# Group norms of z: sums with tokens on partitions, root and reciprocal on four columns, spread over the partitions by TensorE

## The chip, the core and the metric

The kernel runs on one core of a Trainium2 chip. The metric is the device time of one execution in microseconds, a median over runs.

## What is computed

A model block (a Mamba-like mixer with a convolution branch, a hierarchical mixture of 64 experts with two of them per token) is followed by two attention layers, for 512 tokens of width 1024, all in fp32. What matters here is the gated group norm in the mixer:

```python
y = y.reshape(bsz, seq, D_INNER) * jax.nn.silu(z)          # D_INNER = 2048, z = n @ w_in[:, 2048:4096]
gs = D_INNER // SSM_GROUPS                                 # 4 groups of 512 channels
y = _rmsnorm(y.reshape(bsz, seq, SSM_GROUPS, gs), ssm_norm_g.reshape(SSM_GROUPS, gs))
y_ssm = y.reshape(bsz, seq, D_INNER) @ w_ssm_out
# _rmsnorm: y * rsqrt(mean(y * y) + 1e-6) * g
```

So for each token and each group of 512 channels one factor, the reciprocal root of a mean of squares, multiplies 512 channels.

## The kernel before

Everything lies in SBUF with channels on partitions and the 512 tokens in the free dimension. Weights stream through a ring of three 2 MB slots, loaded from SP's queue in the order of a table; a slot is loaded again once the products that read it are done. Each engine has its own program, written out by hand in the order in which it is to run, and engines wait for each other by counting semaphores only. Line numbers are those of the profile.

The stage of the change follows the scan. TensorE makes the 16 chunks of z (128 channels each, eight products of 128x512) into PSUM banks 0 to 2 in turn (loop over c in KI, from L2314), each once the SiLU of three chunks before has emptied its bank. A product of fp32 appears as two records in the profile, so a chunk is 16 records. ScalarE (from L2511) takes the SiLU of chunk c (L2516), then, once VectorE has multiplied, the square of chunk c-1 (L2521) into three buffers ZQ. GpSimd adds the four squares of a group (L2080, L2084) into ZACC; each group of 512 channels is four chunks. TensorE's group_sum (L2309) multiplies ZACC by a 128x128 block of ones, which leaves the sum over 128 partitions on every partition, 512 columns wide. ScalarE's root (L2436) takes the square root of that into the shared tile RSTD, between two table loads, since the SiLU and the root have different tables.

VectorE spends the stage on the convolution of the other branch: 248 filter taps of some 0.66 us (L2784, L2788), two channel chunks in alternation. From tap 132 on, z_step(c) (L2756) is called after every eighth tap: it multiplies the scan's output XS by the SiLU of chunk c (L2759). At c = 7, 11, 15 and 19 it then calls rstd (L2609), a reciprocal on RSTD's 512 columns (L2612), and scales the four chunks of group 0, 1, 2 or 3 by RSTD and the gain (scaled, L2616); norm_done (L2619) lets ScalarE write RSTD again. The last tap comes after step 14, and the steps from 15 on follow each other.

After z, TensorE makes four gate chunks (L2334 on), with the sum of group 3 in front of the third, and then the output products that read the scaled XS (L2345 on):

```python
if c % 4 == 2 and c > 4:                 # L2322, in TensorE's loop over the chunks of z
    if c // 4 >= 3:
        pe.wait_ge(S("rstd_root"), 1 + c // 4 - 2)
    group_sum(c // 4 - 1)
```

Later the same programs go on with the convolution branch, the mixing products, the router and the expert loop, whose weights are loaded by SP once TensorE's counts allow it.

Of the kernel before, what the change touches and what calls it, by code (L numbers as in the profile page):

```python
# [92 lines left out]
def build(nc, a, out):  # L93

    ctx = ExitStack()
    with ctx:
# [56 lines left out]
        NEB, NEB_TAIL = 8, 5  # L153

# [19 lines left out]
        SPARE = sb("SPARE", 4)  # L174
        CVT, VBT = (ap.rearrange("p (q k t) -> p q k t", q=4, k=4) for ap in (S0[:, 4096:8192], S1[:, 0:4096]))
# [149 lines left out]
        def expert_landed(eng, b, j, m):  # L325

            if b == 0:
                i = NSLAB1 + RING_AT[j]
                eng.wait_ge(S(f"slab{i % NSLOT}_landed"), 16 * (i // NSLOT + 1) + 16 * m)
            else:  # L330
                eng.wait_ge(S(f"odd{j}_landed"), 16 * m + 16)
# [11 lines left out]
        def sp_moe(sp):  # L343
            def load(b, j, e):
# [3 lines left out]
                sem = S(f"slab{(NSLAB1 + RING_AT[j]) % NSLOT}_landed") if b == 0 else S(f"odd{j}_landed")  # L348
# [68 lines left out]
        def pe_moe(pe, mm, stats):  # L417
# [5 lines left out]
            pe.wait_ge(S("rstd_root"), 7)  # L423
# [91 lines left out]
        def act_moe(act, squares_done, root):  # L515
            act.wait_ge(S("rstd_used"), 7)
# [177 lines left out]
        SQB, RTB = 24, 8  # L694
# [1309 lines left out]
        def _(pool):  # L2004
# [70 lines left out]
            def group_squares(g):  # L2075
                acc, c = ZACC[:, g % 2, :], 4 * g
                pool.wait_ge(S("zsq_ready"), c + 2)
                if g >= 2:
                    pool.wait_ge(S("zsum"), g - 1)
# [30 lines left out]
            pool.wait_ge(S("zsum"), 4)  # L2110
# [11 lines left out]
        def _(pe):  # L2122
# [186 lines left out]
            def group_sum(g):  # L2309
                pe.wait_ge(S("zsq_used"), 4 * g + 4)  # L2310
                mm(PS[:, 3 + g % 2, :], ones[:, :], ZACC[:, g % 2, :], True, True).then_inc(S("zsum"), 1)

            pe.wait_ge(S("u_ready"), 7)
            for c in range(KI):  # L2314
# [7 lines left out]
                if c % 4 == 2 and c > 4:  # L2322
                    if c // 4 >= 3:
                        pe.wait_ge(S("rstd_root"), 1 + c // 4 - 2)
                    group_sum(c // 4 - 1)

            pe.wait_ge(S("z_silu"), KI)

            for n in range(KD):
                cb = n // 4  # L2330
                if n % 4 == 0:
                    landed(pe, GATE_AT[cb])
                    w = v3(slot(GATE_AT[cb]), 512)
                    for j in range(4):  # L2334
                        if cb:
                            pe.wait_ge(S("gate_sig"), j + 1)
                        elif j == 2:
                            pe.wait_ge(S("rstd_root"), 1 + 2)
                            group_sum(3)
                        elif j == 3:  # L2340
                            pe.wait_ge(S("rstd_root"), 1 + 3)
# [3 lines left out]
                    for kh in range(2):  # L2345
                        landed(pe, SSM_AT[cb, kh])
                        w = v3(slot(SSM_AT[cb, kh]), 512)
                        pe.wait_ge(S("rstd_root"), 1 + 4)
                        pe.wait_ge(S("norm_scaled"), AFTER["yn_ready"] + 8 * kh + 8)
                        pe.wait_ge(S("u_ready"), KD)  # L2350
                        for j in range(4):
                            if cb and kh == 0:
                                pe.wait_ge(S("mix_ready"), j + 1)
                            for k in range(KD):
# [65 lines left out]
        def _(act):  # L2420
# [13 lines left out]
            roots = [0]  # L2434

# [75 lines left out]
            for c in range(KI + 1):  # L2511
# [5 lines left out]
                if c >= 1:  # L2517
# [4 lines left out]
                    if c >= 6 and c % 4 == 2:  # L2522
                        root(3 + (c // 4 - 1) % 2, 512, c // 4, "zsum")
            root(4, 512, 4, "zsum")
# [80 lines left out]
        def _(dve):  # L2605
# [150 lines left out]
            def z_step(c):  # L2756
# [3 lines left out]
                if c >= 7 and c % 4 == 3:  # L2760
                    g = (c - 7) // 4
                    rstd()
                    dve.wait_ge(S("yz_ready"), 4 * g + 4)
                    for k in range(4 * g, 4 * g + 4):
                        scaled(XS[:, k, :], XS[:, k, :], COL[:, C_SNG + k:C_SNG + k + 1], "norm_scaled")
                    norm_done("norm_scaled", AFTER["yn_ready"] + 4 * g + 4)
# [24 lines left out]
            for c in range(z_at, KI + 4):  # L2791
# [113 lines left out]
```

## Time and profile before

| | |
|---|---|
| median of 3 runs | 3145.89 us (3142.96 to 3146.47) |
| the profiled execution | 3154.78 us, its span 3153.2 us |
| TensorE busy | 2637.2 us, 84% of the span |
| VectorE busy | 1245.8 us, 40% |
| ScalarE busy | 750.4 us, 24% |
| GpSimd busy | 652.1 us, 21% |
| moved by DMA | 605.48 MB, 192 GB/s over the span |

Engines in the profile: PE is TensorE's products, PEld its weight loads, DVE VectorE, ACT ScalarE, POOL GpSimd, SP the queue of the loads. L12 is line 12 of the kernel. S is one of the tiles S0 to S3, TAIL a tile that many buffers share (the SiLUs, the squares and their sums among them), nT the normed input. Times in a timeline are microseconds from the start of the span, and "idle before <-X" is how long the engine had nothing to do and who released it. The z stage lies between 433 and 554 us. The granted clock is given as a share of TensorE's 2.4 GHz.

### The profile page before, as it was taken

The numbers are of one execution on the slowest core, as the hardware profiler recorded it, in microseconds if no ns is written. First come the engines' busy times: TensorE is split into PE (matmuls) and PEld (weight loads), VectorE is DVE, ScalarE is ACT, GpSimd is POOL, SyncE is SP. The second block draws the span as 40 slices with busy tenths as digits, with TensorE's granted clock in tenths as the row PEclk, the third lists the DMA queues.
The fourth block names the chain that finished last, engine by engine and source line by source line (L and its number), as shares of the span: only waits on it lengthen the run. The fifth ranks groups of instructions, "written<-read, shape, count | busy, mean of one in ns | idle before, by whom it ended". The sixth has DMA issues, their size and how long they took to land.

```text
span 3153.2 us, 41709 instructions
## 1 busy us (share of the span) xinstructions
PE 2637.2 (84%) x14981; PEld 1570.8 (50%) x14982; DVE 1245.8 (40%) x2243; ACT 750.4 (24%) x1362; POOL 652.1 (21%) x679
## 2 busy tenths in 40 slices
PE   7996999999957666666666665999899999998998
PEld 3444444447842222222222222767558877755687
DVE  3558599415550000000000003852464548235544
ACT  3117002102121111111111111224553113164420
POOL 1005001003430000000000003321065451203642
PEclk9998999999979888888888887999899999988999
DMA  8346222233347999999999995231002223200030
GB/s 228 117 161 223 80 80 77 83 133 107 137 165 314 423 424 424 425 424 424 424 425 424 425 424 213 75 127 54 1 1 81 81 82 122 81 27 1 28 107 27
DMA packets 126997, 605.48 MB, mean 192 GB/s; under 512 B 16437, under 2 KB 27285, under 8 KB 101285
## 3 DMA queue, kind: packets, MB, share of 16 engines
q1 hardware_dynamic: 111776, 581.58, 46.3%
q0 software_dynamic: 12192, 17.53, 2.2%
q10 hardware_dynamic: 2916, 4.85, 0.4%
q8 instruction: 72, 1.18, 0.2%
q14 instruction: 41, 0.33, 0.0%
HBM read 588.73 MB, written 15.11 MB: 192 GB/s over the span
## 4 chain that ended last, share of the span: by engine, by line
PE 61%; DMA 24%; DVE 10%; issue 2%; ACT 2%; POOL 1%; SPq 1%; DVEq 0%; ACTq 0%; POOLq 0%
PE PS L2124 31%; DMA S<-in_w 21%; PE PS L1909 21%; PE PS L979 7%; DVE S L2788 3%; PE PS L1229 1%; DVE TAIL L1650 1%; DVE RSTD L1606 1%; DMA ring<-in_w_ada 1%; SPq L349 0%; POOL nT L908 0%; DMA ring<-decay_rows 0%; DVE TAIL L2716 0%; DVE S L1693 0%; PE PS L470 0%
## 5 line engine op out<-in xcount | busy, mean ns | idle before, releaser
L2124 PE MATMUL PS<-nT,ring 128*128 128x512 f32 x1248 | 557.2, 605 | 21.4 <-ACT TAIL L2516 8.6
L2124 PE MATMUL PS<-S 128*32 128x256 f32 (+3 forms) x3328 | 359.4, 549 | 153.7 <-DMA S<-in_w 132.4
L2124 PE MATMUL PS<-ring,S 128*32 128x256 f32 (+3 forms) x3400 | 343.5, 544 | 161.8 <-DMA ring<-in_w 120.7
L2124 PEld LDWEIGHTS PS<-nT,ring 128*128 128x128 f32 x1248 | 239.0, 194 | 319.1 <-issue 294.5
L2124 PEld LDWEIGHTS PS<-ring,S 128*32 128x32 f32 (+1 forms) x3400 | 144.7, 129 | 333.6 <-issue 303.2
L2124 PEld LDWEIGHTS PS<-S 128*32 128x32 f32 (+1 forms) x3328 | 139.4, 133 | 324.4 <-issue 277.6
L666 DVE TENSOR_TENSOR S<-S,PS 128x128 f32<-128x128 f32 x65 | 18.7, 288 | 711.4 <-ACT S L560 711.4
L409 POOL DMA_DIRECT2D expert_rows<-S x65 | 44.9, 690 | 950.9 <-ACT S L563 876.6
L2788 DVE SCALAR_TENSOR_TENSOR S<-S,COL 128x512 f32<-128x512 f32 x240 | 169.0, 776 | 0.1
L1909 PE MATMUL PS<-S 128*128 128x256 f32 x712 | 165.1, 379 | 0.0
L1939 POOL TENSOR_TENSOR S<-ring 128x512 f32<-128x512 f32 (+1 forms) x49 | 55.8, 1138 | 526.2 <-PE PS L1909 265.2
L560 ACT ACTIVATE S<-PS 128x128 f32<-128x128 f32 x65 | 18.0, 277 | 542.5 <-PE PS L2124 542.5
L970 POOL TENSOR_SCALAR TAIL<-TAIL,DT 128x128 f32<-128x128 f32 (+3 forms) x128 | 76.5, 607 | 330.0 <-DVE TAIL L1794 329.4
L1909 PEld LDWEIGHTS PS<-S 128*128 128x128 f32 x712 | 135.3, 190 | 18.4
L1961 DVE TENSOR_TENSOR TAIL<-PAIR,PS 128x256 f32<-128x256 f32 x46 | 19.4, 421 | 284.7 <-PE PS L1909 284.6
L1909 PE MATMUL PS<-nT,ring 128*128 128x256 f32 x528 | 125.3, 380 | 5.9 <-ACT PAIR L1950 5.0
L1909 PE MATMUL PS<-S,ring 128*128 128x256 f32 x504 | 121.5, 382 | 0.0
L1909 PEld LDWEIGHTS PS<-nT,ring 128*128 128x128 f32 x528 | 99.8, 190 | 23.9 <-ACT PAIR L1950 5.8
L2124 PE MATMUL PS<-S,ring 128*128 128x512 f32 x256 | 110.2, 592 | 0.0
L560 ACT ACT_TABLE_LOAD x65 | 83.4, 1283 | 86.0 <-issue 86.0
L1909 PEld LDWEIGHTS PS<-S,ring 128*128 128x128 f32 x504 | 94.2, 190 | 17.1 <-issue 4.9
L1909 PE MATMUL PS<-TAIL,S 128*128 128x256 f32 x400 | 94.2, 385 | 0.0
(449 smaller groups left out, 3859.8 us busy)
## 6 DMA issues: line engine op xcount, KB each, us to landing
ring<-in_w SPq DMA_DIRECT2D x96, 2048.0 KB, 21.5
S<-in_w SPq DMA_DIRECT2D x96, 2048.0 KB, 21.6
ring<-in_w_in SPq DMA_DIRECT2D x40, 2048.0 KB, 7.8
ring<-in_w_ada SPq DMA_DIRECT2D x12, 2048.0 KB, 12.1
TAIL<-decay_rows SPq DMA_DIRECT2D x20, 640.0 KB, 5.9
expert_rows<-S POOLq DMA_DIRECT2D x65, 128.0 KB, 10.4
ring<-in_w_ssm_out SPq DMA_DIRECT2D x4, 2048.0 KB, 8.4
ring<-in_cmp_w SPq DMA_DIRECT2D x4, 2048.0 KB, 8.2
```

The lines of the kernel that those rows point to most:

```text
L409: pool.dma_start(y_d[window(start, i), :].rearrange("r (t c) -> t r c", c=256), YO).then_inc(S("y_stored"), 16)
L560: act.activation(HS, PS[:, 0, 0:P], ACT.Silu).then_inc(S("hs_ready"), 1)
L970: pool.tensor_scalar(PB[:, u % 4, b, 0:n], PB[:, u % 4, b, 0:n], RS[:, u % 4, b:b + 1], GT[:, t, g0:g0 + 1], ALU.mult, ALU.mult).then_inc( ...
L979: return pe.matmul(o, l, r, start=start, stop=stop, skip_group_check=True)
L1229: m = pe.transpose(PS[:, 4 + b, P * j:P * j + P], PB[:, u % 4, b, P * j:P * j + P], ident[:, :])
L1606: ln(dve.reciprocal(RSTD[:, 0:cols_], RSTD[:, 0:cols_]))
L1650: ln(dve.tensor_tensor(tmp[to], src[of], sin[of], ALU.mult))
L1909: m = pe.matmul(to, lhs[:, i, :], rhs[:, i, :], start=start and i == 0, stop=False, skip_group_check=True)
L1939: pool.tensor_tensor(s_[:, 0], a21, a22, ALU.add).then_inc(S("matrix_sum"), 1)
L1961: ln(dve.tensor_tensor(u_, PAIR1, PS[:, zb, 0:THALF], ALU.add))
L2124: return pe.matmul(o, l, r, start=start, stop=stop)
L2788: dve.scalar_tensor_tensor(out=VB[:, c, :], in0=UB[:, c, k:k + T], scalar=w_, in1=VB[:, c, :], op0=ALU.mult, op1=ALU.add) \
```

## The change

The sum of a group is turned round: four products with 128 tokens of ZACC as weights and one column of ones leave the sums of tokens on partitions, as four columns. ScalarE takes the root of these four columns into a new tile ZROOT (group_root), VectorE the reciprocal of the four columns in place, and TensorE spreads them (group_spread): four products with one column of ZROOT, broadcast, as weights and the identity as moving operand, which leave the factor for 128 tokens each on every partition, in PSUM. VectorE scales four chunks from there, one step later than before (c = 8, 12, 16, 20). Each group has a PSUM bank of its own (3, 4, 5, 7). The semaphore rstd_root no longer counts these roots; the semaphores of the experts' odd buffers are now those of the scan's rows. The two cut places only lower counts of rstd_root and rstd_used by four.

```diff
--- before.py
+++ after.py
@@ -151,6 +151,7 @@
         XD = v3(S1[:, 0:8192], D_INNER)
         BC = v3(S2, T)
         NEB, NEB_TAIL = 8, 5
+        ROWS_LANDED = 16 * (HEADS // NEB)
 
         def head_buffer(h):
             return (h + 3) % NEB
@@ -172,6 +173,8 @@
         RMEAN, VSUM = TAIL[:, 3072:3584], TAIL[:, 3584:4096]
         ZQ, ZACC = v3(TAIL[:, 8192:9728], T), v3(TAIL[:, 9728:10752], T)
         SPARE = sb("SPARE", 4)
+        ZROOT = sb("ZROOT", NT)[:, :]
+        Z_BANK = (3, 4, 5, 7)
         CVT, VBT = (ap.rearrange("p (q k t) -> p q k t", q=4, k=4) for ap in (S0[:, 4096:8192], S1[:, 0:4096]))
         MIX57 = (v3(TAIL[:, 9216:9728], 256), v3(TAIL[:, 10240:10752], 256), v3(S1[:, 0:512], 256))
         MIXU = (v3(TAIL[:, 9728:10240], 256), v3(TAIL[:, 8192:9728], 768)[:, :, 0:256], v3(S1[:, 512:1024], 256))
@@ -328,7 +331,7 @@
                 i = NSLAB1 + RING_AT[j]
                 eng.wait_ge(S(f"slab{i % NSLOT}_landed"), 16 * (i // NSLOT + 1) + 16 * m)
             else:
-                eng.wait_ge(S(f"odd{j}_landed"), 16 * m + 16)
+                eng.wait_ge(S(f"row{j}_landed"), ROWS_LANDED + 16 * m + 16)
 
         def table(eng, row, e, lo, hi):
             return eng.value_load(TAB[0:1, bass.ds(NEXP * row + e, 1)], min_val=lo, max_val=hi)
@@ -345,7 +348,7 @@
                 w = [a["w1"], a["w3"], a["w2"]][j][0]
                 src = w[bass.ds(e, 1)].rearrange("o (p k) n -> (o p) (k n)", p=P)
                 dst = expert_slot(b, j)
-                sem = S(f"slab{(NSLAB1 + RING_AT[j]) % NSLOT}_landed") if b == 0 else S(f"odd{j}_landed")
+                sem = S(f"slab{(NSLAB1 + RING_AT[j]) % NSLOT}_landed") if b == 0 else S(f"row{j}_landed")
                 sp.dma_start(dst, src).then_inc(sem, 16)
 
 
...
@@ -691,7 +694,7 @@
 
 
         SLAB2 = NSLAB1 + 3 * (NEXP // 2)
-        SQB, RTB = 24, 8
+        SQB, RTB = 24, 4
         SQL, RTL, PJL, MGL, MPL, EARLY = 15, 8, 31, 32, 28, 4
         W_KC, W_KW, W_NZ = 4 * 512 + 512, 4 * 512 + 512 + 512, 3352
         SBQ, SBK = v3(S0[:, 0:2048], T), v3(S0[:, 2048:4096], T)
@@ -2076,7 +2079,7 @@
                 acc, c = ZACC[:, g % 2, :], 4 * g
                 pool.wait_ge(S("zsq_ready"), c + 2)
                 if g >= 2:
-                    pool.wait_ge(S("zsum"), g - 1)
+                    pool.wait_ge(S("zsum"), 2 * (g - 2) + 1)
                 pool.tensor_tensor(acc, ZQ[:, c % 3, :], ZQ[:, (c + 1) % 3, :], ALU.add).then_inc(S("zsq_used"), 2)
                 for k in (c + 2, c + 3):
                     pool.wait_ge(S("zsq_ready"), k + 1)
@@ -2107,7 +2110,7 @@
 
             mix_matrix_sums(0)
             pool.wait_ge(S("vsq_ready"), 2)
-            pool.wait_ge(S("zsum"), 4)
+            pool.wait_ge(S("zsum"), 7)
             pool.tensor_tensor(ZACC[:, 0, :], ZQ[:, 0, :], ZQ[:, 1, :], ALU.add).then_inc(S("vsq_used"), 2)
             for k in range(2, KD):
                 pool.wait_ge(S("vsq_ready"), k + 1)
@@ -2308,7 +2311,16 @@
 
             def group_sum(g):
                 pe.wait_ge(S("zsq_used"), 4 * g + 4)
-                mm(PS[:, 3 + g % 2, :], ones[:, :], ZACC[:, g % 2, :], True, True).then_inc(S("zsum"), 1)
+                for t in range(NT):
+                    m = mm(PS[:, Z_BANK[g], t:t + 1], ZACC[:, g % 2, P * t:P * t + P], ones[:, 0:1], True, True)
+                m.then_inc(S("zsum"), 1)
+
+            def group_spread(g):
+
+                pe.wait_ge(S("zroot"), 2 * g + 2)
+                for t in range(NT):
+                    m = mm(PS[:, Z_BANK[g], P * t:P * t + P], ZROOT[:, t:t + 1].to_broadcast([P, P]), ident[:, :], True, True)
+                m.then_inc(S("zsum"), 1)
 
             pe.wait_ge(S("u_ready"), 7)
             for c in range(KI):
@@ -2320,9 +2332,9 @@
                     m = mm(PS[:, c % 3, :], w[:, k, P * (c % 4):P * (c % 4) + P], nT[:, k, :], k == 0, k == KD - 1)
                 m.then_inc(S("chunk_product"), 1)
                 if c % 4 == 2 and c > 4:
-                    if c // 4 >= 3:
-                        pe.wait_ge(S("rstd_root"), 1 + c // 4 - 2)
                     group_sum(c // 4 - 1)
+                if c % 4 == 3 and c > 4:
+                    group_spread(c // 4 - 1)
 
             pe.wait_ge(S("z_silu"), KI)
 
@@ -2335,22 +2347,24 @@
                         if cb:
                             pe.wait_ge(S("gate_sig"), j + 1)
                         elif j == 2:
-                            pe.wait_ge(S("rstd_root"), 1 + 2)
+                            pe.wait_ge(S("u_ready"), KD)
                             group_sum(3)
                         elif j == 3:
-                            pe.wait_ge(S("rstd_root"), 1 + 3)
+                            group_spread(3)
+                            pe.wait_ge(S("norm_scaled"), AFTER["yn_ready"] + 4)
                         for k in range(KD):
                             m = mm(PS[:, j, :], w[:, k, P * j:P * j + P], nT[:, k, :], k == 0, k == KD - 1)
                         m.then_inc(S("gate_product"), 1)
                     for kh in range(2):
                         landed(pe, SSM_AT[cb, kh])
                         w = v3(slot(SSM_AT[cb, kh]), 512)
-                        pe.wait_ge(S("rstd_root"), 1 + 4)
                         pe.wait_ge(S("norm_scaled"), AFTER["yn_ready"] + 8 * kh + 8)
                         pe.wait_ge(S("u_ready"), KD)
                         for j in range(4):
                             if cb and kh == 0:
                                 pe.wait_ge(S("mix_ready"), j + 1)
+                            elif kh == 0 and j in (1, 3):
+                                pe.wait_ge(S("norm_scaled"), AFTER["yn_ready"] + (12 if j == 1 else 16))
                             for k in range(KD):
                                 m = mm(PS[:, 4 + j, :], w[:, k, P * j:P * j + P], XS[:, 8 * kh + k, :],
                                        kh == 0 and k == 0, kh == 1 and k == KD - 1)
@@ -2432,6 +2446,10 @@
                 sq[0] += 1
 
             roots = [0]
+
+            def group_root(g):
+                act.wait_ge(S("zsum"), 2 * g + 1)
+                act.activation(ZROOT, PS[:, Z_BANK[g], 0:NT], ACT.Sqrt, bias=EPSC[:, 0:1], scale=1.0 / 512).then_inc(S("zroot"), 1)
 
             def root(bank, n, count, sums="square_used", bias=EPSC[:, 0:1]):
 
@@ -2520,8 +2538,8 @@
                         act.wait_ge(S("zsq_used"), c - 3)
                     act.activation(ZQ[:, (c - 1) % 3, :], XS[:, c - 1, :], ACT.Square).then_inc(S("zsq_ready"), 1)
                     if c >= 6 and c % 4 == 2:
-                        root(3 + (c // 4 - 1) % 2, 512, c // 4, "zsum")
-            root(4, 512, 4, "zsum")
+                        group_root(c // 4 - 1)
+            group_root(3)
             for n in range(KD):
                 act.wait_ge(S("gate_product"), n + 1)
                 if n >= 4:
@@ -2759,11 +2777,16 @@
                     dve.tensor_tensor(XS[:, c, :], XS[:, c, :], ZS[:, c % 2, :], ALU.mult).then_inc(S("yz_ready"), 1)
                 if c >= 7 and c % 4 == 3:
                     g = (c - 7) // 4
-                    rstd()
+                    dve.wait_ge(S("zroot"), 2 * g + 1)
+                    dve.reciprocal(ZROOT, ZROOT).then_inc(S("zroot"), 1)
+                if c >= 8 and c % 4 == 0:
+                    g = (c - 8) // 4
+                    dve.wait_ge(S("zsum"), 2 * g + 2)
                     dve.wait_ge(S("yz_ready"), 4 * g + 4)
                     for k in range(4 * g, 4 * g + 4):
-                        scaled(XS[:, k, :], XS[:, k, :], COL[:, C_SNG + k:C_SNG + k + 1], "norm_scaled")
-                    norm_done("norm_scaled", AFTER["yn_ready"] + 4 * g + 4)
+                        dve.scalar_tensor_tensor(out=XS[:, k, :], in0=XS[:, k, :], scalar=COL[:, C_SNG + k:C_SNG + k + 1],
+                                                 in1=PS[:, Z_BANK[g], :], op0=ALU.mult, op1=ALU.mult) \
+                            .then_inc(S("norm_scaled"), 1)
 
             GATED_AT = {16: 2, 34: 3, 52: 4, 70: 5, 88: 6, 106: 7}
             Z_FROM, Z_EVERY = 4 * CONV_K + 8, 8
@@ -2788,7 +2811,7 @@
                         dve.scalar_tensor_tensor(out=VB[:, c, :], in0=UB[:, c, k:k + T], scalar=w_, in1=VB[:, c, :],
                                                  op0=ALU.mult, op1=ALU.add) \
                             .then_inc(S("tap") if k < CONV_K - 1 else S("v_ready"), 1)
-            for c in range(z_at, KI + 4):
+            for c in range(z_at, KI + 5):
                 z_step(c)
             dve.wait_ge(S("m_ready"), HEADS)
             dve.wait_ge(S("v_ready"), KD)
```

Where instructions move: first TensorE, from z chunk 6 (the first two rows) on. PS<-TAIL,ones is the sum of a group; in these listings a product is one row entry, so a chunk is 1 + 7. Before:

```order
L2124 MATMUL PS<-nT,ring 128x512 [waits z_silu,slab1_landed]
L2124 MATMUL PS<-nT,ring 128x512 x7
L2124 MATMUL PS<-TAIL,ones 128x512 [waits zsq_used]
L2124 MATMUL PS<-nT,ring 128x512 [waits z_silu,slab1_landed]
L2124 MATMUL PS<-nT,ring 128x512 x7
L2124 MATMUL PS<-nT,ring 128x512 [waits z_silu,slab2_landed]
```

After:

```order
L2127 MATMUL PS<-nT,ring 128x512 [waits z_silu,slab1_landed]
L2127 MATMUL PS<-nT,ring 128x512 x7
L2127 MATMUL PS<-ones,TAIL 128x1 [waits zsq_used]
L2127 MATMUL PS<-ones,TAIL 128x1 x3
L2127 MATMUL PS<-nT,ring 128x512 [waits z_silu,slab1_landed]
L2127 MATMUL PS<-nT,ring 128x512 x7
L2127 MATMUL PS<-ident,ZROOT 128x128 [waits zroot]
L2127 MATMUL PS<-ident,ZROOT 128x128 x3
L2127 MATMUL PS<-nT,ring 128x512 [waits z_silu,slab2_landed]
```

Between chunk 7 and chunk 8 now stand four products that wait for zroot.

Then VectorE, from step 7 (L2759 before, L2777 after) to step 9. Before:

```order
L2759 TENSOR_TENSOR S<-S,TAIL 128x512 [waits z_silu]
L2612 RECIPROCAL RSTD<-RSTD 128x512 [waits rstd_root]
L2616 SCALAR_TENSOR_TENSOR S<-S,COL,RSTD 128x512 [waits yz_ready,dve_step]
L2616 SCALAR_TENSOR_TENSOR S<-S,COL,RSTD 128x512 x3
L2622 MEMSET SPARE 128x1 [waits norm_scaled]
L2788 SCALAR_TENSOR_TENSOR S<-S,COL 128x512 [waits tap] x8
L2759 TENSOR_TENSOR S<-S,TAIL 128x512 [waits z_silu]
```

After:

```order
L2777 TENSOR_TENSOR S<-S,TAIL 128x512 [waits z_silu]
L2781 RECIPROCAL ZROOT<-ZROOT 128x4 [waits zroot]
L2811 SCALAR_TENSOR_TENSOR S<-S,COL 128x512 [waits tap] x8
L2777 TENSOR_TENSOR S<-S,TAIL 128x512 [waits z_silu]
L2787 SCALAR_TENSOR_TENSOR S<-S,COL,PS 128x512 [waits yz_ready,zsum]
L2787 SCALAR_TENSOR_TENSOR S<-S,COL,PS 128x512 x3
L2811 SCALAR_TENSOR_TENSOR S<-S,COL 128x512 [waits tap] x8
L2777 TENSOR_TENSOR S<-S,TAIL 128x512 [waits z_silu]
```

The reciprocal has stayed behind step 7, the four scalings have moved behind step 8.

## Rows read from the trace of the kernel before

**Rows 1.** The page, the chain that ended last, shares by engine.
```profile
PE 61%; DMA 24%; DVE 10%; issue 2%; ACT 2%; POOL 1%; SPq 1%; DVEq 0%; ACTq 0%; POOLq 0%
```

**Rows 2.** The chain in order of time, stretches 300 to 900 and 860 to 1100: start, length (us), what.
```profile
433.10 0.69 DVE S L2753
...
548.76 0.61 DVE S L2759
...
553.99 188.58 PE PS L2124 x452
...
977.43 0.34 SPq L349
977.86 17.21 DMA S<-in_w
```

**Rows 3.** TensorE's timeline, 400 to 760: start, length, what, [idle before <-releaser].
```profile
481.75 27.63 PE L2124 MATMUL PS<-nT,ring 128*128 128x512 f32 x64
...
538.40 7.03 PE L2124 MATMUL PS<-nT,ring 128*128 128x512 f32 x16
553.99 16.80 PE L2124 MATMUL PS<-nT,ring 128*128 128x512 f32 x32 [8.55 <-ACT TAIL L2516]
570.62 1.02 PE L2124 MATMUL PS<-TAIL,ones 128*128 128x512 f32 x2
571.48 13.90 PE L2124 MATMUL PS<-nT,ring 128*128 128x512 f32 x32
585.22 55.10 PE L2124 MATMUL PS<-S,ring 128*128 128x512 f32 x128
...
730.27 3.65 PE L2124 MATMUL PS<-ones,S 128*128 128x1 f32 x32
```

**Rows 4.** VectorE's timeline, 430 to 770.
```profile
499.07 3.34 DVE L2612 RECIPROCAL RSTD<-RSTD 128x512 f32<-128x512 f32 x1
502.45 3.18 DVE L2616 SCALAR_TENSOR_TENSOR S<-S,COL,RSTD 128x512 f32<-128x512 f32 x4
...
510.97 0.68 DVE L2759 TENSOR_TENSOR S<-S,TAIL 128x512 f32<-128x512 f32 x1
511.58 5.38 DVE L2788 SCALAR_TENSOR_TENSOR S<-S,COL 128x512 f32<-128x512 f32 x8
...
517.48 6.39 DVE L2788 SCALAR_TENSOR_TENSOR S<-S,COL 128x512 f32<-128x512 f32 x8
...
530.71 0.68 DVE L2759 TENSOR_TENSOR S<-S,TAIL 128x512 f32<-128x512 f32 x1
...
534.69 2.74 DVE L2616 SCALAR_TENSOR_TENSOR S<-S,COL,RSTD 128x512 f32<-128x512 f32 x4
```

**Rows 5.** ScalarE's timeline, 425 to 770.
```profile
487.71 0.69 ACT L2441 ACTIVATE RSTD<-PS,EPSC 128x512 f32<-128x512 f32 x1
...
495.69 0.60 ACT L2516 ACTIVATE TAIL<-PS 128x512 f32<-128x512 f32 x1 [3.39 <-PE PS L2124]
```

**Rows 6.** TensorE by stretch: from:to, length, busy (instructions), granted clock, DMA share, GB/s.
```profile
554.00:557.00 3.00, 3.00 (x4) 0.50 0.02 5
290.00:294.00 4.00, 3.88 (x28) 0.57 0.77 229
```

**Rows 7.** TensorE's timeline, 215 to 330.
```profile
271.21 2.39 PE L2124 MATMUL PS<-ring,S 128*64 128x128 f32 x28 [2.48 <-DVE ring L2716]
...
290.12 4.00 PE L2124 MATMUL PS<-ring,S 128*64 128x128 f32 x28 [2.45 <-DVE ring L2716]
```

**Rows 8.** Groups by form, and the scalings' line: busy us, mean ns (the line: min/median/max ns).
```profile
L592 DVE RECIPROCAL S<-PS 128x4 f32<-128x4 f32 x1 | 0.2, 183 | 2.4 <-PE PS L2124 2.4
...
L534 ACT ACTIVATE S<-S 128x4 f32<-128x4 f32 x1 | 0.2, 189 | 0.0
...
L2720 DVE SCALAR_TENSOR_TENSOR S<-S,DSK,PS 128x512 f32<-128x512 f32 x16 | 11.8, 738 | 2.7 <-PE PS L2124 2.7
...
L2616 DVE SCALAR_TENSOR_TENSOR S<-S,COL,RSTD x24: 739/747/1827, 502.4 to 764.4; 128x512 f32<-128x512 f32 x24
```

More of the change, by code:

```diff
@@ L422, in pe_moe @@
             m.then_inc(S("router_product"), 1)
-            pe.wait_ge(S("rstd_root"), 7)
+            pe.wait_ge(S("rstd_root"), 3)
             for t in range(NT):
@@ L515, in act_moe @@
         def act_moe(act, squares_done, root):
-            act.wait_ge(S("rstd_used"), 7)
+            act.wait_ge(S("rstd_used"), 3)
             act.dma_start(POSI, a["positions_2"].to_broadcast([P, T])).then_inc(S("pos_landed"), 16)
```

## The prediction

> **What bounds the kernel now.** The page comes first: the chain that ended last is 61% TensorE and only 10% VectorE [rows 1], so the question is where VectorE has its share. The chain in order of time answers: from the last gated product at 433.10 us to z step 13 at 548.76 us it is VectorE's, then ScalarE has some 4 us (a root between two table loads, then a SiLU), and from 553.99 us TensorE runs 188.58 us without a break [rows 2]. So the stage that the change edits lies on the chain, with VectorE as its bound.
>
> TensorE's own timeline shows the same from the other side. It runs ahead: two chunks of products take 585.22 - 571.48 = 13.74 us, 6.87 us a chunk; chunk 7 of z starts at 481.75, chunk 15 at 538.40 and ends at 545.3 us, and then it idles 8.55 us for the last SiLU of z [rows 3]. (I call VectorE's multiplication by SiLU(z) of chunk c "step c".) Step 7 ends near 499.1 us, where the reciprocal starts, though its chunk was ready at 481.75 + 6.87 = 488.6; step 8 starts at 510.97, and step 11 at 530.71 [rows 4]. TensorE's lead over VectorE is thus 10 us at step 7 and about 15 us at step 8 (the SiLU of chunk 8 is at 495.69 [rows 5]). This lead is what hides TensorE's work here.
>
> **The change, part by part.** All stretches are those of the profiled execution.
>
> *Removed from VectorE.* Each group's step does a reciprocal on 512 columns between the step and the four scalings: 502.45 - 499.07 = 3.38 us [rows 4]. The new one has four columns; the row of that form has 0.18 us [rows 8]. Two groups come before step 13, so VectorE's chain would be 2 x 3.2 = 6.4 us shorter if it never waited. The memset goes too, 0.06 us, nothing beside the rest.
>
> *Sums on TensorE.* One product of 512 columns (0.86 us, from 570.62 to the next product at 571.48) becomes four with one column. Sixteen of these took 3.65 us, so four take 0.9 us [rows 3]. Nothing gained or lost.
>
> *Root on ScalarE.* The two table loads stay; the activation falls from 0.69 us to 0.19 us, the row of four columns [rows 5, 8]. For groups 0 to 2 it falls into time in which ScalarE waits for a chunk, so I take nothing.
>
> *Spreads on TensorE, new.* Four products of 128 columns a group. No row has this form; below, they cost the 0.9 us of four one-column products, whose weight loads are as wide; above, that and the 0.86 us of 512 streamed columns one after the other, 1.7 us [rows 3]. Loads overlap products elsewhere in these rows, so I take 0.9 us, four times.
>
> *The waits of the spreads, new.* This decides. The spread of group 0 stands in TensorE's queue behind chunk 7 and before chunk 8, and waits for the reciprocal, which VectorE issues only behind step 7. Queued behind it are chunks 8 to 15 and all that follows. Chunk 7 ends at 488.65 us; step 7 ends at 499.1 and the small reciprocal at 499.3. TensorE idles 10.6 us where it had a lead. I then follow both engines:
>
> 1. Spread 499.3 to 500.25. The idle time costs clock as well: after the 8.55 us before 553.99, the granted clock was 0.50 in the next 3 us, which is the lower level of 1.2 GHz [rows 6], and two chunks took 570.62 - 553.99 = 16.63 us against 13.74 us at 2.4 GHz [rows 3], so 2.9 us more. Chunk 8 therefore ends at 500.25 + 6.87 + 2.9 = 510.0 us. VectorE has done its eight filter taps (5.4 us, one with GpSimd beside it a microsecond more [rows 4]) by about 506 and waits.
> 2. SiLU 0.6, step 8 0.6: it ends at 511.3 us, against 511.6 before. But now the scalings of group 0 come behind it, where before they were done. They take 2.7 to 3.2 us in the rows [rows 4]; I take 3.0, so 514.3 us. The 3.2 us saved are spent, and 2.7 us more.
> 3. From step 8 to step 11, taps and steps take 530.71 - 510.97 = 19.7 us [rows 4]. Step 11 ends at 534.0, the reciprocal at 534.25. TensorE ended chunk 11 at 510.0 + 3 x 6.87 + 0.9 = 531.5 and idles 2.75 us. Idle times of this size went both ways: 2.48 us before 271.21 left 28 products at 2.39 us, 2.45 us before 290.12 made them 4.00 us [rows 7], with a granted clock of 0.57 on average [rows 6]. What ran before here is dense, so I take no fall, and 2.9 us as the upper end.
> 4. Spread to 535.2, chunk 12 to 542.1, and step 12 waits for it; then TensorE is the bound: chunks 13 to 15 and a sum, 20.6 + 0.9, end at 563.6 us. SiLU, step 15 and reciprocal take 1.5 us, the third spread 0.9: the gate products start at 566.0 us, against 553.99 before. The idle 1.5 us is too short for the clock, so the 2.9 us that the lower clock cost behind 553.99 is not paid there again: 12.0 - 2.9 = 9.1 us late.
> 5. The last spread, between gate products 2 and 3, is a plain 0.9 us; its reciprocal has 6.9 us of cover. The state space output products, 585.22 before [rows 3], start near 595.3.
>
> **Sum: +10.0 us.** The scalings now read the factor from PSUM. The row of the same operation with a PSUM operand has a mean of 738 ns, the scalings from SBUF a median of 747 ns [rows 8]; nothing. The Trainium skill, page "VectorE: DVE Perf Modes", section on the TRN2 errata, gives a PSUM source 120 cycles of fixed cost where SBUF has 58, at 0.96 GHz. By that the four scalings on the path would add an estimated 0.26 us and the sum would be 10.3; the trace does not bear it out. In the other direction, GpSimd's additions run beside these scalings, and a group that meets one takes 3.18 us, one that doesn't 2.74 us [rows 4]. The Trainium skill, page "SBUF — State Buffer", section "SBUF: two separate sides", lets only VectorE operations with two SBUF inputs collide with GpSimd; by that the new form would be free of it, and step 2 would be 0.3 us shorter. The rows cannot tell.
>
> *What else is moved.* GpSimd waits for the sum of group 0 or 1 by new numbers, long satisfied. Loads on SP's queue that wait for the gate products and for VectorE's later weight sums come some 10 us later, like their users. The semaphores that experts now share with the rows of the scan change no instruction. Nothing later gives the delay back: TensorE has no gap in the 188.58 us from 553.99 [rows 2], and the loads of the experts that bound the next 1000 us are issued by what TensorE has done (977.43, then 17.21 us of transfer [rows 2]).
>
> The profiled execution took 3154.78 us, 8.9 above the median of the runs. The change adds the same to either: 3164.8 there, **3145.89 + 10.0 = 3155.9** for the median.
>
> **The rivals.**
> - *The second gap drops the clock too.* 2.9 us more, +12.9, 3158.8. For it, the gap at 290.12; against it, the one at 271.21 and the dense work before.
> - *No gap costs clock in a stage this dense.* Chunk 8 ends 2.9 us earlier and the whole line moves up: +7.1, 3153.0. Against it the rows behind 553.99.
> - *The delay is covered in part.* If VectorE catches up during its waits (GpSimd's additions then fall into idle time and no longer stretch its taps, 1 us for each of four), 4 us come back, or more if the spread is late for fewer chunks: +2 to +6, 3148 to 3152. For it, the tap rows of 6.39 against 5.38 us [rows 4]; against it, chunks 12 to 15 are TensorE's bound whatever VectorE does.
> - *Faster.* The reciprocal's 6.4 us come through because the spread does not hold TensorE. It decides at one point: between the small reciprocal and step 8 VectorE has 5.4 us of taps (6.4 with an addition beside them). If spread, chunk and SiLU (0.9 + 6.87 + 0.6 = 8.4 us) fit into that, nothing waits. Then TensorE ends z near 548.1 (545.4 and three spreads), does not idle long, keeps its clock (-2.9), and starts the gates 5.9 us early: -5.9 - 2.9 + 0.9 = -7.9, 3138.0. For it, that 13 us of VectorE on the bounding chain vanish in all; against it, 8.4 is more than 5.4 even at full clock.
>
> **Chances.** A measurement of this kernel tells 0.2%, 6.3 us, from no change. Forecast 0.52, second clock fall 0.16, no clock fall 0.07, covered in part 0.15, faster 0.08; 0.02 for slower than all of these. Slower by over 0.2%: 0.77. Within it: 0.15. Faster: 0.08. The range takes in the first three with the bounds of the spreads (4 x 0.8 us above 3158.8) and the upper part of the fourth: 3149.5 to 3162.0.
>
> **What would show it.** In the new profile: an idle time of 10 to 11 us on TensorE before the first 128x128 products of group 0, released by VectorE's four-column reciprocal; the granted clock near 0.5 just behind it; step 8 on VectorE waiting for a SiLU, its scalings behind it; a second idle time of 2 to 3 us at group 1; the z stage ending near 563 us in place of 545 and the output products starting near 595 us. I am wrong if TensorE reaches the gate products before 556 us, if the spreads find their reciprocal done, or if the 188 us behind 553.99 turn out to have slack.

## The result, and the profile after

| | before | after |
|---|---|---|
| median | 3147.36 us (3141.45 to 3156.14, 20 runs) | 3155.22 us (3150.18 to 3162.43, 20 runs) |
| ratio to before, 95% interval | | 1.0021 (1.0014 to 1.0028) |
| difference of the two medians | | +7.9 us |
| TensorE busy | 2637.2 us, 84% | 2622.5 us, 83% |
| VectorE busy | 1245.8 us, 40% | 1233.8 us, 39% |
| the stage | 152.12 us | 160.09 us |

By the ratio on record the changed kernel is slower by 0.21%, which is 6.6 us (4.4 to 8.8); the two medians themselves differ by 7.9 us, inside that interval. Where a total has an interval below, it is by the ratio. VectorE has 12 us less to do and the kernel is slower all the same. "The stage" is, here and below, the time from the start of the last gated product on VectorE (433.10 in [rows 2]) to the start of the first output product on TensorE (585.22 in [rows 3]): 152.12 us before, and 591.60 - 431.51 = 160.09 us after. It grew by 8.0 us. The next stretch has no part in the difference: from the first output product to the root of the next norm (ScalarE, 888.16 us before, 894.54 after) it is 302.94 us in both traces.

Why a stage and not the span: the profiled execution of after has a span of 3149.8 us, shorter than the 3153.2 us of before, although its stage is longer. The traces differ in two later stretches, whatever the kernel. From that root to SP's first load for the second layer (1898.82 us before, 1901.96 after) it takes 1010.7 us in before's profile and 1007.4 in after's, and between 1005.9 and 1011.0 over the ten profiles of this study; two of them reach the root at 900.16 and 900.13 us and then take 1011.0 and 1005.9. From SP's first load for the second layer to the end it takes 1254.4 us in before's profile and 1247.8 in after's, and between 1245.8 and 1256.8 over the ten profiles of this study. So places are read from the traces and totals from many runs.

The chain that ended last, from the page of after; [rows 1] before:

```profile
PE 63%; DMA 24%; DVE 8%; ACT 2%; issue 1%; POOL 1%; SPq 1%; DVEq 0%; ACTq 0%; POOLq 0%
```

VectorE has lost two points of the chain and TensorE has gained two. The chain in order of time shows where (start, length, what; [rows 2] before):

```profile
431.51 0.69 DVE S L2771
...
495.88 1.67 DVE S L2777
497.69 31.15 PE PS L2127 x80
528.86 0.61 ACT TAIL L2534
529.49 0.69 DVE S L2777
530.33 29.53 PE PS L2127 x80
...
561.35 187.60 PE PS L2127 x474
```

Before, the chain was VectorE's up to step 13 at 548.76. Now it leaves VectorE at step 7: three stretches of TensorE, joined by a SiLU, a step and the small reciprocal. TensorE's timeline (start, length, what, [idle before <-releaser]; [rows 3] before):

```profile
480.12 7.11 PE L2127 MATMUL PS<-nT,ring 128*128 128x512 f32 x16
497.69 2.08 PE L2127 MATMUL PS<-ident,ZROOT 128*128 128x128 f32 x8 [10.46 <-DVE ZROOT L2781]
499.56 21.51 PE L2127 MATMUL PS<-nT,ring 128*128 128x512 f32 x48
520.90 0.95 PE L2127 MATMUL PS<-ones,TAIL 128*128 128x1 f32 x8
521.71 7.11 PE L2127 MATMUL PS<-nT,ring 128*128 128x512 f32 x16
530.33 1.16 PE L2127 MATMUL PS<-ident,ZROOT 128*128 128x128 f32 x8 [1.50 <-DVE ZROOT L2781]
531.32 20.77 PE L2127 MATMUL PS<-nT,ring 128*128 128x512 f32 x48
...
561.35 1.16 PE L2127 MATMUL PS<-ident,ZROOT 128*128 128x128 f32 x8 [1.50 <-DVE ZROOT L2781]
562.34 13.90 PE L2127 MATMUL PS<-nT,ring 128*128 128x512 f32 x32
576.08 0.95 PE L2127 MATMUL PS<-ones,TAIL 128*128 128x1 f32 x8
...
583.84 1.05 PE L2127 MATMUL PS<-ident,ZROOT 128*128 128x128 f32 x8
...
591.60 55.10 PE L2127 MATMUL PS<-S,ring 128*128 128x512 f32 x128
```

Chunk 7 ends at 487.2 us; then TensorE idles 10.46 us for the reciprocal of group 0, and chunks 8 to 15 stand behind that. The rest of the stage is TensorE's own work with two idle times of 1.50 us. The idle time of 8.55 us that stood before the gate products [rows 3] is gone, and the two gate chunks behind it take 13.74 us (562.34 to the sum at 576.08) where they took 16.63.

VectorE's timeline ([rows 4] before):

```profile
497.47 0.16 DVE L2781 RECIPROCAL ZROOT<-ZROOT 128x4 f32<-128x4 f32 x1
...
508.00 0.69 DVE L2777 TENSOR_TENSOR S<-S,TAIL 128x512 f32<-128x512 f32 x1 [3.13 <-ACT TAIL L2534]
508.61 2.72 DVE L2787 SCALAR_TENSOR_TENSOR S<-S,COL,PS 128x512 f32<-128x512 f32 x4
...
529.49 0.69 DVE L2777 TENSOR_TENSOR S<-S,TAIL 128x512 f32<-128x512 f32 x1
530.10 0.17 DVE L2781 RECIPROCAL ZROOT<-ZROOT 128x4 f32<-128x4 f32 x1
```

The reciprocal of 3.34 us is one of 0.16 us, and VectorE gives most of that back at once: it waits 3.13 us for the SiLU of chunk 8, and again before steps 12 and 15.

TensorE in four stretches of after (from:to, length, busy time and instructions per engine, granted clock, DMA share, GB/s; [rows 6] before):

```profile
490.00:494.00 4.00, 0.00 (x0) 0.00 (x0) 4.00 (x8) 0.63 (x1) 0.00 (x0) 0.60 1.05 403
494.00:498.00 4.00, 0.31 (x1) 0.32 (x2) 4.00 (x6) 0.00 (x0) 3.82 (x3) 0.50 0.06 23
498.00:501.00 3.00, 3.00 (x10) 2.23 (x10) 3.00 (x3) 0.00 (x0) 2.19 (x2) 0.50 0.02 5
501.00:504.00 3.00, 3.00 (x8) 1.33 (x7) 3.00 (x5) 0.00 (x0) 0.00 (x0) 0.99 0.00 0
```

The clock falls to 1.2 GHz (0.50) during the idle time and is back at 2.4 GHz from about 501 us on. It does not fall at the two idle times of 1.50 us: the three chunks behind the first of them take 20.6 us.

### The profile page after: what moved, and what is told of

Its sections match the earlier page's. It is cut to its first block, busy times and chain, and to the rows that moved or that the text cites. A ratio compares the mean times of both kernels' runs of the same rounds, so it can differ in the third digit from the quotient of the medians.

```text
span 3149.8 us, 41809 instructions
## 1 busy us (share of the span) xinstructions
PE 2622.5 (83%) x15037; PEld 1560.8 (50%) x15038; DVE 1233.8 (39%) x2239; ACT 748.3 (24%) x1362; POOL 653.2 (21%) x679
## 4 chain that ended last, share of the span: by engine, by line
PE 63%; DMA 24%; DVE 8%; ACT 2%; issue 1%; POOL 1%; SPq 1%; DVEq 0%; ACTq 0%; POOLq 0%
PE PS L2127 33%; DMA S<-in_w 22%; PE PS L1912 21%; PE PS L982 6%; DVE S L2811 2%; PE PS L1232 1%; DMA TAIL<-decay_rows 1%; DVE TAIL L1653 1%; DVE TAIL L2734 0%; SPq L352 0%; POOL nT L911 0%; DVE RSTD L1609 0%; DVE TAIL L727 0%; DVE S L1696 0%; DVE PS L1792 0%
```

## The experiments

My theory and its rivals had to be told apart. My theory: the wait of the spread, in front of TensorE's chunks, costs the time; the products and sums are small, and the gain of the reciprocal is real. The rivals: the added products cost it; VectorE was not the bound before, so that nothing could be gained; or the clock, not the wait as such, is the price.

The stages of all runs, from one profile each, and the totals against the runs of before on the same chip. The ratio is the one on record; it is not the quotient of the medians, so the difference of the medians stands beside it:

| run | stage, us | against before | ratio (95%) | that in us | medians, us | runs, this and before |
|---|---|---|---|---|---|---|
| before | 585.22 - 433.10 = 152.12 | | | | | |
| after | 591.60 - 431.51 = 160.09 | +8.0 | 1.0021 (1.0014 to 1.0028) | +6.6 | +7.9 | 20, 20 |
| after, again | 591.61 - 430.28 = 161.33 | +9.2 | 1.0013 (1.0003 to 1.0023) | +4.1 | +5.9 | 11, 29 |
| spreads two chunks later | 575.32 - 430.16 = 145.16 | -7.0 | 0.9982 (0.9972 to 0.9993) | -5.7 | -6.2 | 12, 23 |
| spreads one chunk later | 581.90 - 429.92 = 151.98 | -0.1 | 1.0013 (1.0004 to 1.0023) | +4.1 | +2.7 | 12, 23 |
| idle time filled | 592.74 - 434.28 = 158.46 | +6.3 | 1.0043 (1.0027 to 1.0058) | +13.5 | +11.3 | 6, 23 |
| idle time filled, again | 593.02 - 434.54 = 158.48 | +6.4 | 1.0022 (1.0012 to 1.0032) | +6.9 | +6.9 | 12, 29 |
| three reciprocals | 597.23 - 434.12 = 163.11 | +11.0 | 1.0052 (1.0038 to 1.0067) | +16.4 | +14.0 | 6, 23 |
| the wait alone | 596.93 - 430.74 = 166.19 | +14.1 | 1.0035 (1.0021 to 1.0049) | +11.0 | +12.5 | 6, 29 |
| the products alone | 584.75 - 431.66 = 153.09 | +1.0 | 1.0003 (0.9992 to 1.0014) | +0.9 | +2.2 | 12, 29 |

From the first output product to the root of the next norm it takes 302.93 to 303.20 us in all of them but the last, which has 304.89.

### Spreads two chunks later

On the changed kernel. TensorE spreads group g behind chunk 4g + 9 in place of 4g + 7, and VectorE scales one step later.

```diff
-                if c % 4 == 3 and c > 4:
-                    group_spread(c // 4 - 1)
+                if c % 4 == 1 and c > 8:
+                    group_spread(c // 4 - 2)
...
                             pe.wait_ge(S("u_ready"), KD)
+                            group_spread(2)
                             group_sum(3)
...
-                if c >= 8 and c % 4 == 0:
-                    g = (c - 8) // 4
+                if c >= 9 and c % 4 == 1:
+                    g = (c - 9) // 4
...
-            for c in range(z_at, KI + 5):
+            for c in range(z_at, KI + 6):
```

> The change with each spread two chunks of z later in TensorE's program (behind chunks 9 and 13, the third before the sum of group 3), the scalings behind steps 9, 13, 17 and 21. Measure: from the start of the last gated product (433.10 before, 431.51 after) to the first output product, 152.1 us before and 160.1 after. Theory A (the loss is the spreads' wait for the reciprocal in TensorE's order, and its clock): the reciprocal is done when TensorE comes, no idle time over 1 us before a spread, VectorE's 6.4 us come through, the stage takes 145 us and the median is some 7 us below before. Theory B (the loss is the added work itself, spreads and scalings from PSUM): the stage stays near 160 us and the median 6 us above before.

Measured: stage 145.16 us; median 3142.5 us (12 runs) against 3148.66 (23), by the ratio 5.7 us faster (2.2 to 8.8). TensorE's timeline of this run:

```profile
478.76 20.85 PE L2127 MATMUL PS<-nT,ring 128*128 128x512 f32 x48
499.45 1.05 PE L2127 MATMUL PS<-ident,ZROOT 128*128 128x128 f32 x8
...
545.07 14.00 PE L2127 MATMUL PS<-nT,ring 128*128 128x512 f32 x32 [0.69 <-ACT TAIL L2535]
558.91 1.05 PE L2127 MATMUL PS<-ident,ZROOT 128*128 128x128 f32 x8
...
575.32 40.08 PE L2127 MATMUL PS<-S,ring 128*128 128x512 f32 x93
```

No spread waits. The one idle time left is 0.69 us, the SiLU of chunk 15. The gates start 545.07 - 430.16 = 114.91 us into the stage, against 120.89 before: 6.0 us earlier, and the two gate chunks at the full clock give the other 2.8 us, less 1.8 us for two spreads. The chain of this run says who sets these 6.0 us:

```profile
479.87 64.53 PE PS L2127 x174
```

It is TensorE without a break up to 544.40 us: of its 8.55 us of idle time 0.69 are left, and two spreads take 1.8. VectorE no longer bounds the stage. Its own gain is read at step 14, which starts 547.24 - 430.16 = 117.08 us into the stage against 555.59 - 433.10 = 122.49 before: 5.4 us, near the 6.4 of the shorter reciprocals. So a faster VectorE could not have gained much more here, and the same instructions with another place in TensorE's queue turn a loss into a gain. This version beats both kernels.

### Spreads one chunk later

On the changed kernel. Group g is spread behind chunk 4g + 8; VectorE is unchanged.

```diff
-                if c % 4 == 3 and c > 4:
-                    group_spread(c // 4 - 1)
+                if c % 4 == 0 and c > 4:
+                    group_spread(c // 4 - 2)
...
+                        elif j == 1:
+                            group_spread(2)
```

> The same with each spread one chunk later (behind chunks 8 and 12, the third behind the first gate chunk), the scalings where the change has them. Theory A: TensorE idles 3.7 us instead of 10.5 before the first spread and under 1 us before the second, step 8 does not wait for its SiLU, the stage takes some 149 us, 3 us less than before. Theory B: as the change, 160 us.

Measured: stage 151.98 us, 3 us above what I expected. TensorE's timeline:

```profile
478.53 13.98 PE L2127 MATMUL PS<-nT,ring 128*128 128x512 f32 x32
496.10 2.08 PE L2127 MATMUL PS<-ident,ZROOT 128*128 128x128 f32 x8 [3.59 <-DVE ZROOT L2783]
497.97 15.98 PE L2127 MATMUL PS<-nT,ring 128*128 128x512 f32 x32
513.78 0.95 PE L2127 MATMUL PS<-ones,TAIL 128*128 128x1 f32 x8
...
528.41 1.05 PE L2127 MATMUL PS<-ident,ZROOT 128*128 128x128 f32 x8
```

The idle time is down from 10.46 to 3.59 us, and no later spread waits. What I had missed is the clock: the spread takes 497.97 - 496.10 = 1.87 us where the one at 528.41 takes 0.89, and the two chunks behind it 513.78 - 497.97 = 15.81 us where two take 13.74 elsewhere: 0.98 + 2.07 = 3.05 us. The granted clock is 0.50 from 497 to 500 us and 0.73 over the four after. That is the whole difference. The total is another matter: with a stage like before's, the kernel is slower by 4.1 us (1.3 to 7.2) by the ratio, by 2.7 between the medians (3151.32 against 3148.66). No row that I read explains this, and it stays open.

### The idle time filled

On the changed kernel: twelve products that nothing reads, 10.3 us of work, in front of the first spread. The wait stays, the idle time goes.

```diff
+                if c == 7:
+                    pe.wait_ge(S("u_ready"), KD)
+                    for _ in range(12):
+                        mm(PS[:, 6, :], ones[:, :], nT[:, 0, :], True, True)
```

> The change with twelve products of 128x512 into a free bank between chunk 7 and the first spread, whose results nobody reads; they fill the idle time. Theory A with the lower clock as part of the price: the granted clock stays at 1.0, the spread takes 1.0 us in place of 1.9 and the next three chunks 20.6 in place of 21.3; the stage is 1.6 us shorter than with the change (158.5 us). Rival (the clock costs nothing, VectorE bounds anyway): 160.1 us again.

Measured: stage 158.46 us. TensorE's timeline:

```profile
489.83 10.46 PE L2127 MATMUL PS<-nT,ones 128*128 128x512 f32 x24
500.44 1.16 PE L2127 MATMUL PS<-ident,ZROOT 128*128 128x128 f32 x8
501.44 20.77 PE L2127 MATMUL PS<-nT,ring 128*128 128x512 f32 x48
522.04 0.95 PE L2127 MATMUL PS<-ones,TAIL 128*128 128x1 f32 x8
```

The spread and the three chunks behind it take 1.00 + 20.60 us in place of 1.87 + 21.34 in after: 1.6 us is what the clock cost there. The stage is shorter by as much (160.09 - 158.46). The other 6.3 us of the loss stay, so the wait as such is the greater part. The total, +13.5 us by the ratio and 11.3 between the medians, did not fit a shorter stage, and rests on six runs.

The same kernel in more runs:

> The kernel of e3 once more: its stage was 1.6 us shorter than that of the change, but its median 11 us above before's, where the stage says 6. If that was scatter of the runs, the median now lies 1 to 2 us below that of e5. If the filling products cost time somewhere else, it lies 3 us or more above e5 again.

Measured: stage 158.48 us, and +6.9 us in twelve runs. The stage repeats to 0.02 us; the excess of the first total does not. Totals of six runs carry several microseconds of scatter here.

### The changed kernel again

> The change itself, once more, beside the others of this call. If the stage of 160.1 us is the whole effect, its median lies 8 us above before's and the stretch from the first output product to the root of the next norm is again 302.9 us.

Measured: stage 161.33 us, total +4.1 us (0.9 to 7.2). The rows of TensorE differ from those of after in one place:

```profile
496.46 2.08 PE L2127 MATMUL PS<-ident,ZROOT 128*128 128x128 f32 x8 [10.46 <-DVE ZROOT L2781]
498.33 22.74 PE L2127 MATMUL PS<-nT,ring 128*128 128x512 f32 x48
520.91 0.95 PE L2127 MATMUL PS<-ones,TAIL 128*128 128x1 f32 x8
```

The same idle time of 10.46 us, but the three chunks take 22.58 us where they took 21.34. Against 20.60 at full clock, and with the spread's 0.88 us, the clock cost 2.9 us here and 1.6 in after. That is the difference between the two stages (161.33 - 160.09 = 1.24). One kernel thus pays two prices for one gap. The granted clock shows where the price lies; this is the repetition's line for the stretch in which after has 0.99:

```profile
501.00:504.00 3.00, 3.00 (x7) 0.78 0.00 0
```

By these shares after was at the lower clock until about 501.0 us, 3.3 us behind the start of its spread, and the repetition until about 502.3, 5.8 us behind it. The price is half of that time. Why the time differs is not shown.

### The wait alone

On the kernel before: TensorE waits for the first scaling of a group behind chunks 7 and 11, and nothing else is changed.

```diff
+                if c in (7, 11):
+                    pe.wait_ge(S("norm_scaled"), AFTER["yn_ready"] + c - 6)
```

> The kernel before, with nothing but two waits more in TensorE's program: behind chunks 7 and 11 it waits for the first scaling of group 0 and 1. No product is added and the long reciprocals stay. Theory A (the wait is what costs): TensorE idles some 14 us behind chunk 7, the stage grows from 152.1 to about 163 us and the median by 8 to 12 us. Theory B (the added products and the scalings from PSUM cost): no more than 1 us.

Measured: stage +14.1 us. TensorE's timeline:

```profile
500.87 22.57 PE L2124 MATMUL PS<-nT,ring 128*128 128x512 f32 x48 [14.45 <-DVE S L2618]
523.28 1.02 PE L2124 MATMUL PS<-TAIL,ones 128*128 128x512 f32 x2
...
536.63 23.46 PE L2124 MATMUL PS<-nT,ring 128*128 128x512 f32 x48 [5.46 <-DVE S L2618]
559.93 1.02 PE L2124 MATMUL PS<-TAIL,ones 128*128 128x512 f32 x2
```

This is the change's first two waits without its products and without its gain, and it costs more than the change: two idle times, 14.45 and 5.46 us, each with a price in clock. Three chunks take 22.41 and 23.30 us against 20.60, together 4.5 us. Both gaps are longer than after's since the wait is for a scaling, behind a reciprocal of 3.34 us.

### The products alone

On the kernel before: four products of the spread's shape in the spread's four places, waiting for nothing.

```diff
+                if c % 4 == 3 and c > 4:
+                    pe.wait_ge(S("u_ready"), KD)
+                    for t in range(NT):
+                        mm(PS[:, 6, P * t:P * t + P], ident[:, :], ones[:, :], True, True)
...
                         elif j == 3:
                             pe.wait_ge(S("rstd_root"), 1 + 3)
+                            for t in range(NT):
+                                mm(PS[:, 6, P * t:P * t + P], ident[:, :], ones[:, :], True, True)
```

> The kernel before, with nothing but the products of the four spreads more (four of 128x128 each, of the identity and ones into a free bank) at the places of the change, waiting for nothing. Theory A: the first three lie in the 8.55 us that TensorE idles anyway, the fourth shows: the stage grows by 0.9 us, the median by as much. Theory B: the stage grows by 4 us or more.

Measured: stage +1.0 us, total +0.9 us (-2.5 to +4.4). TensorE's timeline:

```profile
487.18 1.05 PE L2124 MATMUL PS<-ones,ident 128*128 128x128 f32 x8
488.07 20.77 PE L2124 MATMUL PS<-nT,ring 128*128 128x512 f32 x48
...
552.53 16.90 PE L2124 MATMUL PS<-nT,ring 128*128 128x512 f32 x32 [5.86 <-ACT TAIL L2522]
```

Four such products take 488.07 - 487.18 = 0.89 us. The three in the z stage come out of the idle time before the gates, 8.55 - 3 x 0.89 = 5.88 against 5.86 measured; the fourth is the 0.9 us that shows. The rival of the products falls. The 304.89 us behind this stage, 2.0 more than elsewhere, do not speak for it: 1.7 of them lie at 730 us, where 32 records of one-column products take 4.39 us (3.65 before, [rows 3]) and the chunk behind them 9.71 (8.78 before), with a granted clock of 0.56 from 732 to 736 us where before's trace has 0.72. The profile shows no idle time of TensorE there.

### Three reciprocals

On the kernel before: two more reciprocals of 512 columns for each group (two reciprocals undo each other, so the factor stays the same).

```diff
                     rstd()
+                    for _ in range(2):
+                        link(dve.reciprocal(RSTD[:, :], RSTD[:, :]))
```

> The kernel before with three reciprocals of 512 columns per group in place of one (two of them undo each other). If VectorE is the bound of this stage, the 6.8 us of each of the first two groups show in full: TensorE's idle time before the gates grows from 8.55 to some 22 us and the stage from 152.1 to 165.6 us. If the reciprocals have cover, the stage grows by less than 3 us, and the change never had 6.4 us to win.

Measured: stage +11.0 us. TensorE and VectorE:

```profile
566.08 16.72 PE L2124 MATMUL PS<-nT,ring 128*128 128x512 f32 x32 [19.26 <-ACT TAIL L2516]
```

```profile
497.46 0.68 DVE L2759 TENSOR_TENSOR S<-S,TAIL 128x512 f32<-128x512 f32 x1
498.06 3.35 DVE L2612 RECIPROCAL RSTD<-RSTD 128x512 f32<-128x512 f32 x1
501.44 6.74 DVE L2764 RECIPROCAL RSTD<-RSTD 128x512 f32<-128x512 f32 x2
```

Two groups come before step 13, so 4 x 3.36 = 13.4 us are added to VectorE there, and the idle time before the gates grows by 19.26 - 8.55 = 10.7 us. About 2 us are missing. They lie ahead of the reciprocals: from the stage's start to the first reciprocal it is 498.06 - 434.12 = 63.94 us here and 499.07 - 433.10 = 65.97 before; step 7 took 0.68 us, and before 1.75 beside an addition of GpSimd, and the two taps ahead of it 0.99 against 1.94. With that, VectorE was the bound of the stage to about 0.3 us, and the rival that it was not falls.

## Why the prediction held, and where it did not

The forecast was +10.0 us to 3155.9; measured were +6.6 us (4.4 to 8.8) by the ratio, +7.9 between the medians, and a median of 3155.22. That the absolute time is off by 0.7 us only is luck: the difference of the medians was 2.1 us smaller than forecast, and the median of before over 20 runs is 1.5 us above the one I started from. By the interval the forecast difference was too large by 1.2 us or more.

- **What bounds the stage: right.** Lengthening VectorE's work by 13.4 us moved the gates by 11, and freeing it with no wait in TensorE's way moved them 6.0 us the other way, until TensorE itself was the bound.
- **The gain that was not waited for: right in size**, 6.4 us forecast for VectorE, 5.4 us at its step 14 with the spreads two chunks later. The 6.0 us at the gates are TensorE's idle time used up, as the rival "faster" had reckoned it (5.9).
- **The sums and spreads: right.** Four one-column products 0.81 us (0.9 expected), a spread 0.89 (0.9).
- **Step 1, the first idle time: right,** 10.46 us against 10.6. Its clock price, 2.9 us, was right in one trace and 1.6 in the other. I had taken it from one row behind another gap; it is not a constant.
- **Step 2: right in kind.** Step 8 waited for its SiLU (3.13 us), and the scalings fell behind it. They took 2.63 us to the next tap, not 3.0. The rule of the Trainium skill that I had set aside (page "SBUF — State Buffer", "SBUF: two separate sides", collisions for two SBUF inputs, or for a two-port mode, which the prediction left out) agrees with the trace: an addition of GpSimd ran at 508.56, beside the scalings at 508.61, and they were not stretched; the form with both inputs in SBUF took 3.18 us in that case [rows 4].
- **The factor from PSUM: right that it costs nothing.** The median of the sixteen scalings in after is 743 ns, against 747 from SBUF [rows 8]. The dearer PSUM source of the Trainium skill (page "VectorE: DVE Perf Modes", section on the TRN2 errata) does not show in them.
- **Step 3: this is the step that failed, in size.** I had VectorE as the bound from step 8 to step 11 and so a second idle time of 2.75 us. Measured were 1.50, and again 1.50 at group 2. I had step 11 end 534.0 - 433.1 = 100.9 us into the stage; it ended at 530.09 - 431.51 = 98.6. Of these 2.3 us, 1.1 come from step 8, which was earlier by as much since chunk 8 had paid less clock; they move both engines and leave the gap alone, and the repetition, whose chunk 8 paid in full, has 1.50 us too. The gap lost the rest: 0.4 are the scalings, and 0.9 are taps: between steps 8 and 11 one run of eight was stretched by GpSimd to 6.40 us, where before there were two of that kind. VectorE was then ready just when chunk 11's SiLU ended (529.47, step 11 at 529.49), and what is left is the round trip from the chunk's end over SiLU (0.6), step (0.6) and reciprocal to the spread: 1.50 us. It cannot be shorter however fast the taps are, and at group 2, where step 15 waited 2.70 us, it was not longer. That the clock would not fall at this gap was right.
- **Steps 4 and 5: right.** The gates start 562.34 - 431.51 = 130.83 us into the stage, 9.9 us later than before (12.0 expected); 2.9 us of clock come back there (16.63 to 13.74), and the last spread adds 0.89.
- **The two missing microseconds** of after's stage (8.0 against 10.0) are 1.25 us of step 3 and the 1.3 us by which the first clock fall was cheaper, less half a microsecond: a chunk ahead of an idle time takes 7.11 us to its end, not 6.87, and that happened twice. In the repetition the clock cost the full 2.9 us, and the stage was +9.2.
- **The rivals.** "Covered in part" (+2 to +6) names what shrank the gap at group 1, VectorE's taps less often stretched, but by 0.9 us where the rival had 4 or more. "No gap costs clock" fell, at 1.6 and 2.9 us; that its +7.1 is near the total is no evidence for it. "Faster" asked for a spread that holds nothing up, and fell in this kernel. Its sum, -7.9 us, is about what the stage does when the spreads come two chunks later (-7.0). "The second gap drops the clock too" fell at 1.50 us, but a gap of 5.46 us in the wait alone did it.

**Left open.** The stage accounts for 8.0 and 9.2 us, the ratios for 6.6 and 4.1, with intervals that reach 8.8 and 7.2, and the medians for 7.9 and 5.9. With the spreads one chunk later the ratio says +4.1, the medians +2.7 and the stage -0.1. These differences have the size of the scatter in the expert loop and behind the second layer's first load, but one profile a kernel cannot show that it is that, nor that nothing later gives a part of the delay back, as the prediction had it. Why the same gap of 10.46 us costs 1.6 us of clock in one execution and 2.9 in another was not tried.

## What to carry to other kernels

When a long operation on a busy engine is replaced by a short one and a round trip through another engine, the length of the new operations says little (0.9 us each here); what stands behind the wait in that engine's queue decides. Count the lead that the engine has at this point: TensorE was 10 us ahead, and a wait placed there gives away the whole lead at once, 10.46 us. Issue the producer early and put the consumer as many chunks later as its round trip is long; two chunks of 6.87 us made the same instructions 5.7 us faster than before in place of 6.6 slower. The gain has a bound as well: it ends where TensorE's own idle time (8.55 us) is used up.

## What was not expected of the hardware

- A shorter idle time was not cheaper in clock; how long the clock stayed low behind it made the price. The 3.59 us with the spreads one chunk later cost 3.05 us; the 10.46 us of the changed kernel 1.6 and 2.9 us in two executions; in the wait alone 5.46 us cost 2.7 (23.30 - 20.60) and 14.45 us cost 1.8 (22.41 - 20.60). Idle times of 1.50 us cost nothing in any of the four executions that have them.
- The clock also fell where the profile shows no idle time: behind 32 records of one-column products the next chunk took 8.78 us before and 9.71 in the products alone, where a chunk takes 6.87.
- Products that nothing reads kept the clock at 2.4 GHz through the wait, and this gave 1.6 us against the one execution and 2.9 against the other.
- An operation with one input from PSUM ran beside GpSimd's additions unstretched (2.72 us for four), where the form with both inputs in SBUF met one and took 3.18, and a step with both in SBUF 1.75 us in place of 0.68.
